# Two layers of a hybrid trunk on one core: the context tokens go through the mixers alone, ahead of the sample tokens

## The chip, the cores and the metric

The program runs on one core of a Trainium2 chip. The metric is the device time of one execution in microseconds (us). Times of one instruction are in us or ns, as stated beside them.

## What is computed

Two request groups share one set of weights: 128 context tokens and 512 sample tokens, each of width 1024. Each group goes through two layers. The groups don't read each other's tokens: the sample tokens start their scans from given states, the context tokens from zero. So the order in which the two groups run is free.

```python
def _layer(x, cond, p, lb, rot, s0):
    mod = jax.nn.silu(cond) @ p['ada_w'] + p['ada_b']
    sh1, sc1, g1, sh2, sc2, g2 = jnp.split(mod[:, None, :], 6, axis=-1)
    h = x * (1.0 + sc1) + sh1
    mix, finals = _token_mix(h, p, lb, rot, s0)
    x = _layernorm(ALPHA * x + g1 * mix, p['ln_g'][0], p['ln_b'][0])
    h = x * (1.0 + sc2) + sh2
    ffn = _peer(h, p['peer_wq'], p['peer_subkeys'], p['peer_u'], p['peer_v'])
    x = _layernorm(ALPHA * x + g2 * ffn, p['ln_g'][1], p['ln_b'][1])
    return x, finals
```

`_token_mix` projects h with one wide matrix, runs three mixers (gated DeltaNet, retention, HGRN), each in two directions over the sequence, and merges their outputs through gates and an output matrix. `_peer` is the expert part. For each token and each of 8 heads it scores 128 + 128 keys, takes the top 16 of each side, the top 16 of their 256 sums, and so 128 experts a token:

```python
        u = jnp.take(u_tab, idx, axis=0)
        act = jax.nn.gelu(jnp.einsum('prkd,pd->prk', u, xb))
        v = jnp.take(v_tab, idx, axis=0)
        return jnp.einsum('prk,prkd->pd', gate * act, v)
```

Each token needs its own 128 rows of 1024 numbers of the u table and 128 of the v table.

## The kernel before

**Tiling.** Tokens stand in five blocks of 128, one token a partition: blocks 0 to 3 are the sample, block 4 is the context. Everything is float32. A layer has two parts.

**The mixers** take all five blocks at once. Weights come in slabs of 1024x512 (2 MB) into two buffers. A projection (`products`, L773) makes 128 features at a time: 16 matmul instructions over the 512 sample columns and 16 over the 128 context columns (L780). The stages of a layer are, in order: modulation, DeltaNet projection (dnp), recurrence (dn), output (dno); retention projection (rtp), recurrence (rt), output (rto); HGRN projection (hgp), recurrence (hg), output (hgo). The recurrences take a turn for each of the five blocks. ScalarE evaluates the activation functions (L1301 and its neighbours: SiLU, then a norm's functions, then others), each kind with a table load ahead of it. The four turns of HGRN that have room carry matmuls and loads of another kind: rows of the modulation of a later use, each a 2 MB slab of `ada_w` (`CHUNKS`, `IN_TURN`, L302); in layer 0 the five turns carry 3, 3, 2, 2 and 2 rows, in layer 1 they carry 2, 2, 2, 2 and none.

Then group A (blocks 3 and 4) is merged in 24 steps (`merge_step`), gets its residual and layer norm, and its queries and key scores. The same for group B (blocks 0, 1, 2) is hidden in the expert part of the two blocks of A.

**The expert part** takes the blocks in the order A then B (`ORDER`), so e = 0 and 1 are blocks 3 and 4. For block e:
- VectorE routes (L2118 to L2190): 28 steps for each of 8 heads make the 128 indices of every token.
- GpSimd issues 128 gathers of u rows and then 128 of v rows (L2395). One gather brings one row to each of 128 partitions, 512 KB. A gather goes into a ring of row buffers and waits until its buffer is free (`need_slot`, L2368). The ring has 8 rows while the blocks of A run, since the other memory still holds group B's tiles, and 21 rows after.
- VectorE makes a dot product of each u row with its token (`dots`, L2235).
- The v rows are summed with their coefficients: three of four on TensorE, through a diagonal matrix that ScalarE makes (L1232, L1598), one of four on VectorE (L2269).
- `finish` (L2192) adds the two sums, the modulation, the residual and the layer norm. It works on one tile, `XE`, which the DMA queue of SyncE loads from a scratch tensor and stores back.

**Order.** Each engine has its own program, written out by hand, and waits on semaphores. SyncE (SP) issues every plain DMA in program order, and a wait on it holds everything behind it. GpSimd issues every gather in its program order, and a wait on it holds its later gathers and its merge adds alike. The routing, `finish` and the residual of group B are Python generators: VectorE's program takes so many steps of them after each dot product or each VectorE sum (`aside`).

## Time and profile before

| | |
|---|---|
| runs | 6471.74, 6432.04, 6452.06 us; median 6452.06 |
| span of the profiled execution | 6472.3 us |
| TensorE matmul busy | 4725.0 us, 73% |
| VectorE busy | 4026.9 us, 62% |
| GpSimd busy | 3089.2 us, 48% |
| ScalarE busy | 1249.8 us, 19% |
| moved by the DMA engines | 1620.89 MB, mean 250 GB/s, of which the gathers 1342.34 MB |

PE is TensorE's matmuls, PEld its weight loads, DVE VectorE, ACT ScalarE, POOL GpSimd. A share is that of the whole span. The kernel alternates between two kinds of stretch, twice: the mixers, and the expert part. The slices of the profile page show the alternation in the DMA engines' line, one digit for each fortieth of the span (9 is 90% or more):

```
PE   7999998987856628090879999989879564553628
DVE  2561457169778787868335614561886877879772
DMA  4001123469999999999930010225799999999997
```

The view of busy time by stretch, below, has in each row: the stretch (first and last us of it), its length, then busy us with the count of instructions of PE, PEld, DVE, ACT and POOL, then the TensorE clock that was granted (1.00 is full speed), the busy share of the core's DMA engines, and GB/s.

The times of a stage are found by the first instruction of its lines. In layer 1 the stages begin at 3313.9 (DeltaNet projection), 3457.7 (recurrence), 3729.0 (output), 3768.9 (retention projection), 3891.2 (recurrence), 3938.8 (output), 3978.7 (HGRN projection), 4120.2 (recurrence), 4331.9 (output), 4371.8 (merge A), 4500.9 (residual), 4542.1 (queries) and 4576.8 us (expert part).

### The profile page before, as it was taken

Reading aid. Unit: us, or ns where it says so; the run is one execution under the profiler, and the core shown is the slowest. Engines: PE = TensorE matmul, PEld = TensorE weight load, DVE = VectorE, ACT = ScalarE, POOL = GpSimd, SP = SyncE. Lnnn points to the kernel's source line nnn. Section 1 sums busy time; section 2 is a strip of 40 time slices with the busy share of each in tenths; the row PEclk is TensorE's granted clock in tenths of the full one; section 3 lists DMA queues with packets and bytes.
Section 4 is the critical chain, followed back from the end, with each engine's and each line's share of the span. In section 5 each row is a group of like instructions: output and inputs, shape, how many; then the busy total and the mean of one; then the engine's idle time right before and its main releaser. Section 6 shows DMA issues by size and latency. Waiting matters only on the chain. (4 is left out here: it accounts for less than half of the span.)

```text
span 6472.3 us, 53699 instructions
## 1 busy us (share of the span) xinstructions
PE 4725.0 (73%) x18289; PEld 2808.4 (43%) x18289; DVE 4026.9 (62%) x8153; ACT 1249.8 (19%) x2552; POOL 3089.2 (48%) x2828
## 2 busy tenths in 40 slices
PE   7999998987856628090879999989879564553628
PEld 3795645754323213040347956557534221221203
DVE  2561457169778787868335614561886877879772
ACT  2531232110211102020224311420112111111101
POOL 0000013037777777777700000220477777777775
PEclk8999999999978869595989999999989787776859
DMA  4001123469999999999930010225799999999997
GB/s 162 27 1 43 36 79 105 173 258 345 389 341 374 374 397 377 381 392 362 400 139 27 1 52 27 79 73 192 292 364 394 328 370 386 400 380 405 373 399 320
DMA packets 505384, 1620.89 MB, mean 250 GB/s; under 512 B 48128, under 2 KB 60566, under 8 KB 504934
## 3 DMA queue, kind: packets, MB, share of 16 engines
q0 software_dynamic: 368640, 1342.34, 54.0%
q1 hardware_dynamic: 136474, 275.12, 12.0%
q8 instruction: 149, 2.44, 0.2%
q14 instruction: 121, 0.99, 0.0%
HBM read 1603.55 MB, written 16.35 MB: 250 GB/s over the span
## 5 line engine op out<-in xcount | busy, mean ns | idle before, releaser
L1232 PE MATMUL ps<-slab,arena 128*128 128x512 f32 x896 | 403.1, 604 | 617.4 <-ACT arena L1598 611.9
L1232 PE MATMUL ps<-states,arena 128*128 128x512 f32 x1104 | 505.3, 606 | 189.0 <-ACT arena L1598 175.2
L1598 ACT ACTIVATE arena<-consts,arena 128x128 f32<-128x128 f32 x960 | 378.0, 401 | 1222.8 <-PE ps L1232 1218.5
L780 PE MATMUL ps<-hT,slab 128*128 128x512 f32 (+1 forms) x2048 | 564.9, 438 | 6.1 <-DVE arena L1779 6.1
L2395 POOL DMA_INDIRECT arena<-in_peer_u,peer_idxs x400 | 490.4, 1226 | 154.4 <-issue 98.8
L1232 PE MATMUL ps<-arena 128*128 128x512 f32 x1200 | 535.6, 595 | 9.2 <-ACT arena L1598 5.1
L1232 PEld LDWEIGHTS ps<-slab,arena 128*128 128x128 f32 x896 | 171.1, 194 | 843.7 <-issue 837.6
L1232 PE MATMUL ps<-hT,arena 128*128 128x512 f32 x544 | 244.6, 601 | 368.4 <-ACT arena L1598 367.5
L2241 DVE CUSTOM_DVE_ANT_0 arena<-arena 128x1024 f32<-128x1024 f32 x400 | 493.6, 1242 | 31.0 <-DMA arena<-in_peer_u,peer_idxs 27.8
L2395 POOL DMA_INDIRECT states<-in_peer_u,peer_idxs x300 | 354.3, 1181 | 281.0 <-PE ps L1188 149.0
L2350 POOL TENSOR_TENSOR slab<-slab,arena 128x256 f32<-128x256 f32 x140 | 156.0, 1139 | 672.1 <-ACT slab L1524 672.1
L2395 POOL DMA_INDIRECT arena<-in_peer_v,peer_idxs x400 | 409.6, 1024 | 125.9 <-issue 102.5
L1152 PE MATMUL ps<-hT,slab 128*128 128x256 f32 (+1 forms) x1536 | 435.9, 438 | 3.0 <-DVE arena L1779 3.0
L780 PEld LDWEIGHTS ps<-hT,slab 128*128 128x128 f32 x2048 | 313.6, 192 | 256.0 <-issue 256.0
L1232 PEld LDWEIGHTS ps<-states,arena 128*128 128x128 f32 x1104 | 211.1, 194 | 469.1 <-issue 463.1
L2322 POOL TENSOR_TENSOR arena<-arena,consts 128x512 f32<-128x512 f32 x20 | 25.8, 1307 | 814.4 <-DVE arena L1860 814.4
L2241 DVE CUSTOM_DVE_ANT_0 states<-states,arena 128x1024 f32<-128x1024 f32 x300 | 371.4, 1240 | 63.9 <-DMA states<-in_peer_u,peer_idxs 58.0
L2241 DVE CUSTOM_DVE_ANT_0 slab<-slab,arena 128x1024 f32<-128x1024 f32 x296 | 360.7, 1224 | 39.7 <-DMA slab<-in_peer_u,peer_idxs 29.5
L2395 POOL DMA_INDIRECT states<-in_peer_v,peer_idxs x300 | 315.8, 1053 | 115.4 <-issue 69.2
L2395 POOL DMA_INDIRECT slab<-in_peer_u,peer_idxs x296 | 327.5, 1107 | 90.2 <-issue 89.9
L1232 PEld LDWEIGHTS ps<-arena 128*128 128x128 f32 x1200 | 224.2, 190 | 308.2 <-issue 294.6
L1152 PEld LDWEIGHTS ps<-hT,slab 128*128 128x128 f32 x1536 | 296.6, 193 | 126.8 <-issue 5.2
(319 smaller groups left out, 8964.6 us busy)
## 6 DMA issues: line engine op xcount, KB each, us to landing
slab<-in_w_in SPq DMA_DIRECT2D x50, 2048.0 KB, 8.0
slab<-in_ada_w SPq DMA_DIRECT2D x23, 2048.0 KB, 8.1
arena<-in_w_branch SPq DMA_DIRECT2D x24, 1024.0 KB, 10.4
arena<-mod_scratch SPq DMA_DIRECT2D x32, 512.0 KB, 9.1
slab<-in_w_out SPq DMA_DIRECT2D x8, 2048.0 KB, 11.2
slab<-in_peer_wq SPq DMA_DIRECT2D x6, 2048.0 KB, 8.8
arena<-in_peer_u,peer_idxs POOLq DMA_INDIRECT x400, 6.4
arena<-in_peer_v,peer_idxs POOLq DMA_INDIRECT x400, 6.3
```

The source lines that it names most:

```text
L780: last = mm(bank(i0 + c, part), wt[:, k, c * P:(c + 1) * P], hT[:, k, t0:t0 + tn], start=(k == 0), stop=(k == KC - 1))
L1152: last = mm(ps[i % 2][:, 0:tn], slab_at(l, ("merge", g, m, hf))[:, k, c * P:(c + 1) * P], hT[:, k, t0:t0 + tn], start=(k == 0), stop=(k == ...
L1232: last = mm(ps[4 + half][:, :], diag[i % DIAGS], row(e, 1, j)[:, 512 * half:512 * half + 512], start=(i == 0), stop=(j == PE_SLOTS[-1]))
L1598: fn(diag[i % DIAGS], C["ident"], ACT.Copy, scale=PK["coef"][:, j:j + 1]).then_inc(diag_ready, 1)
L2241: v.tensor_tensor_reduce(out=row(e, 0, j), in0=row(e, 0, j), in1=h_block(e), scale=1.0, scalar=0.0, op0=ALU.mult, op1=ALU.add, accum_out=P ...
L2322: dn.pool.mark(g_.tensor_tensor(U["GRm"], U["GRm"], bc_mid(C[f"neg{d}"], H), ALU.add), ("GRm", d, n))
L2350: hg.pool.mark(g_.tensor_tensor(x, x, halves4(HG["k"][:, H * d:H * d + H, block_cols(n, d)], lv, d), ALU.mult), ("XK", lv, d, n))
L2395: g_.indirect_dma_start(out=row(e, table, j), out_offset=None, in_=rows_of, in_offset=bass.IndirectOffsetOnAxis(ap=PKU["idxs"][:, e * SLOT ...
```

## The change

The blocks are split into two sets, P (the context, block 4) and S (the sample, blocks 0 to 3). Each layer passes P alone through all mixers, its merge, residual and queries. Then S goes through the mixers. Every weight slab of the mixers is loaded and used once for each set.

Among the sample's mixers stands the context's expert part, e = 0:
- its routing, on VectorE: 6 of the 224 steps with each chunk of the DeltaNet projection, 3 at each level and direction of the recurrence's inversion, and the rest in the output stage;
- its 128 dot products: 44 in the retention projection ahead of the rotation, 3 after each turn of the retention, 24 in retention's output stage, 4 after each of the 12 chunks of the HGRN projection, with what is left behind them. Their ring has five rows;
- its 128 sums, now all on VectorE: 14 in HGRN's output stage, 4 after each of 24 steps of merge A, one with each step of residual A, the rest behind. Their ring has six rows.

GpSimd issues the gathers of both in its own program at the answering places (`fetch`), ahead of the dots and sums by 4 and 5 rows.

Groups are now P = (4), A = (2, 3), B = (0, 1). In the expert part e = 1 and 2 (A) run with a ring of 8 rows, e = 3 and 4 (B) with one of 22. `finish(0)` and `finish(1)` both stand among the dots of e = 2; the one tile `XE` is stored and loaded again between them.

The rows of the modulation are spread anew. Layer 0 has 4 early rows, 3 in the context's one DeltaNet turn and 3 in its one HGRN turn, and 3 in each of the four HGRN turns of the sample. Layer 1 has one row in each of the first two HGRN turns of the sample. The given states of the sample are loaded once the context's states are stored. The order of SyncE's DMAs is written anew for this.

```diff
+SETS = ("P", "S")
+SET_BLOCKS = {"P": (NS,), "S": tuple(range(NS))}
...
-        BLOCKS = {"A": (3, 4), "B": (0, 1, 2)}
-        ORDER = BLOCKS["A"] + BLOCKS["B"]
+        BLOCKS = {"P": (4,), "A": (2, 3), "B": (0, 1)}
...
+        ORDER = BLOCKS["P"] + BLOCKS["A"] + BLOCKS["B"]
...
-        IN_TURN = [(3, 3, 2, 2, 2), (2, 2, 2, 2, 0)]
...
+        DN_ROWS = {(0, "P"): 3, (0, "S"): 0, (1, "P"): 0, (1, "S"): 0}
+        IN_TURN = {(0, "P"): (3,), (0, "S"): (3, 3, 3, 3), (1, "P"): (0,), (1, "S"): (1, 1, 0, 0)}
...
+                for e in (0, 1):
+                    if e:
+                        sp.wait_ge(xe_stored, 16 * e)
+                        load_expert_block(l, e)
+                    store_expert_block(l, e)
...
+        RINGS = {("P", 0): [U3, XTRA, ST0, U0, U1], ("P", 1): [U3, XTRA, ST0, ST1, ST2, U2]}
+        for table in (0, 1):
+            RINGS["A", table] = [ST0, ST1, ST2, MROW, U3, XTRA, U2, LOW]
+            RINGS["B", table] = list(range(len(ring)))
...
+        DOTS_AT = {"rtp": 44, "rt": 3, "rto": 24, "hgp": 4}
+        SUMS_AT = {"hgo": 14, "merge": 4}
+        LEAD = (4, 5)
...
+                routes, dots0 = (routing(0, 0, R_HEADS), prompt_dots(l)) if s == "S" else ((), ())
...
+                    prompt(dots0, DOTS_AT["rtp"])
                     for c in range(2 * H):
                         w(rtp.pe, ("rot", c))
...
                     rt_tail(n)
-                    zero_state(rt, n, 1)
+                    prompt(dots0, DOTS_AT["rt"])
...
-                branch_norm(rto, 1)
+                branch_norm(rto, 1, (dots0, DOTS_AT["rto"]))
...
+                        hgp.dve.mark(ts(HG["k"][:, c - H, 0:tn], HG["k"][:, c - H, 0:tn], lb_one[:, c % H:c % H + 1], None, ALU.mult), ("k", c))
+                    prompt(dots0, DOTS_AT["hgp"])
...
-                branch_norm(hgo, 2)
+                branch_norm(hgo, 2, (sums0, SUMS_AT["hgo"]))
...
+                def mix(g, steps, many):
+
+                    mixer(l, SET_OF[g])
+                    merge[g].dve.begin()
+                    for i in range(24):
+                        merge_step(g, i)
+                        for _ in range(many):
+                            next(steps, None)
+                    merge[g].join(dve)
+                    for _ in residual(g):
+                        if many:
+                            next(steps, None)
+                    resid[g].join(dve)
+                    keys(g)
+
+                ex[0].dve.begin()
+                mix("P", iter(()), 0)
+                mix("A", sums0, SUMS_AT["merge"])
...
                 def finish_and_residual():
                     yield from finish(0)
+                    yield from finish(1)
                     yield from residual("B")
-                ex[1].dve.begin()
-                dots(1, finish_and_residual(), lambda j: 1 if j >= 6 else 0, (0, 30, 32, 34))
+                ex[2].dve.begin()
+                dots(2, finish_and_residual(), lambda j: 1 if j >= 6 else 0, (0, 40, 42, 44))
...
+                if s == "S":
+                    pool.wait_ge(routed, R_HEADS)
+                    fetch(u0, LEAD[0] + DOTS_AT["rtp"])
                 rtp.join(pool)
...
+                if s == "S":
+                    pool.wait_ge(dot_done, SLOTS)
+                    fetch(v0, LEAD[1] + SUMS_AT["hgo"])
                 hgo.join(pool)
...
+                for g in ("P", "A"):
+                    mixer(l, SET_OF[g])
+                    merge[g].pool.begin()
+                    for i in range(24):
+                        merge_step(g, i)
+                        if g == "A":
+                            fetch(v0, SUMS_AT["merge"])
```

## Rows read from the trace of the kernel before

**Rows 1.** Busy time by stretch, expert part: u half of e = 0, e = 2 in each layer.

```profile
1376.80:1618.50 241.70, 196.73 (x594) 112.83 (x594) 215.45 (x509) 14.71 (x29) 176.45 (x144) 0.95 0.96 356
2194.10:2546.00 351.90, 174.52 (x402) 77.34 (x401) 281.85 (x624) 44.84 (x107) 273.89 (x256) 0.75 1.00 387
5396.30:5743.10 346.80, 176.13 (x405) 77.33 (x404) 282.61 (x625) 44.84 (x107) 268.75 (x256) 0.75 1.01 393
```

**Rows 2.** The same view, mixers of layer 1, stage by stage; one output stage stands.

```profile
3313.90:3457.70 143.80, 134.18 (x523) 82.39 (x523) 58.71 (x82) 80.75 (x127) 0.00 (x0) 0.91 0.15 49
3457.70:3729.00 271.30, 258.97 (x2241) 255.14 (x2241) 166.19 (x241) 84.19 (x150) 25.14 (x20) 0.99 0.00 1
3768.90:3891.20 122.30, 112.09 (x352) 56.29 (x353) 18.64 (x28) 17.51 (x49) 0.70 (x1) 0.98 0.17 58
3891.20:3938.80 47.60, 43.13 (x361) 42.83 (x361) 35.77 (x51) 5.22 (x9) 11.89 (x10) 0.94 0.00 1
3938.80:3978.70 39.90, 37.45 (x148) 21.43 (x148) 15.73 (x17) 9.78 (x14) 0.00 (x0) 1.00 0.10 34
3978.70:4120.20 141.50, 139.97 (x465) 73.74 (x465) 35.29 (x79) 53.12 (x72) 0.00 (x0) 0.99 0.14 50
4120.20:4331.90 211.70, 178.68 (x1049) 126.54 (x1049) 172.31 (x298) 69.16 (x181) 76.25 (x70) 0.91 0.23 80
4371.80:4500.90 129.10, 127.50 (x576) 111.48 (x577) 10.19 (x24) 10.47 (x25) 11.58 (x16) 0.98 0.53 186
4500.90:4542.10 41.20, 30.55 (x80) 14.57 (x81) 19.87 (x24) 8.29 (x12) 0.00 (x0) 0.91 0.52 190
4542.10:4576.80 34.70, 33.18 (x146) 28.43 (x147) 20.20 (x83) 6.13 (x16) 0.98 (x1) 0.96 0.30 102
```

**Rows 3.** Timeline of PE: start us, us, engine line op out<-in shape xcount.

```profile
199.10 17.47 PE L780 MATMUL ps<-hT,slab 128*128 128x512 f32 x64
216.40 1.26 PE L875 MATMUL ps<-consts,arena 128*128 128x128 f32 x10
...
3546.43 1.95 PE L927 MATMUL ps<-arena 128*128 128x128 f32 x16
3548.22 1.11 PE L936 MATMUL ps<-arena 128*128 128x128 f32 x8
```

**Rows 4.** Timeline of ACT, the same columns: a table load and two functions.

```profile
160.06 1.28 ACT L1301 ACT_TABLE_LOAD   x1
161.35 0.63 ACT L1301 ACTIVATE arena<-arena 128x512 f32<-128x512 f32 x1
161.89 0.29 ACT L1302 ACTIVATE arena<-arena 128x128 f32<-128x128 f32 x1
```

**Rows 5.** Busy time by stretch, single HGRN turns with three, two and no rows.

```profile
891.20:947.00 55.80, 46.82 (x233) 26.63 (x234) 34.46 (x62) 16.74 (x41) 17.34 (x14) 0.88 0.33 114
1045.60:1088.00 42.40, 37.13 (x218) 24.84 (x217) 34.63 (x61) 13.81 (x36) 15.62 (x14) 0.96 0.29 100
4293.40:4331.90 38.50, 27.12 (x187) 26.16 (x186) 34.49 (x58) 11.06 (x32) 12.39 (x14) 0.82 0.00 0
```

**Rows 6.** Timelines of POOL and DVE: the first gather, the first dot product.

```profile
1376.85 1.11 POOL L2395 DMA_INDIRECT states<-in_peer_u,peer_idxs  x1 [74.57 <-PE ps L1188]
...
1384.31 1.22 DVE L2241 CUSTOM_DVE_ANT_0 states<-states,arena 128x1024 f32<-128x1024 f32 x1 [9.78 <-DMA states<-in_peer_u,peer_idxs]
1385.46 0.08 DVE L2241 DVE_READ_ACCUMULATOR2_ANT arena<- 128x1 f32 x1
```

**Rows 7.** Groups of instructions: dots and VectorE sums; busy us, mean ns | idle before.

```profile
L2241 DVE CUSTOM_DVE_ANT_0 arena<-arena 128x1024 f32<-128x1024 f32 x400 | 493.6, 1242 | 31.0 <-DMA arena<-in_peer_u,peer_idxs 27.8 <-DVE peer_idxs L2175 1.8
L2269 DVE SCALAR_TENSOR_TENSOR arena<-arena 128x1024 f32<-128x1024 f32 x94 | 120.8, 1285 | 163.5 <-DMA arena<-in_peer_v,peer_idxs 163.3
```

**Rows 8.** Timeline of DVE, routing: the first instruction of a head and the next.

```profile
4551.69 0.29 DVE L2104 MAX8 arena<-arena 128x8 f32<-128x128 f32 x1 [8.40 <-ACTq L1563]
4562.37 0.29 DVE L2104 MAX8 arena<-arena 128x8 f32<-128x128 f32 x1 [0.18 <-DVE peer_idxs L2175]
```

More of the change, by code:

```diff
@@ new lines, in _ @@
+                load_slabs(l, ("dn", "P", 2), ("hgg", "P"))
+                if l == 0:
+                    late = FIRST_ROW[l, "S"]
+                    sp.wait_ge(row_summed, late)
+                    sp.dma_start(mod_dram[0, :, EARLY * 512:STATIC_ROWS * 512], EARLY_ROWS[:, EARLY * 512:STATIC_ROWS * 512]).then_inc(rows_stored, 16)
+                    stored += 16
+                first = names.index(("merge", "P", 0, 0))
+                for name in names[first:first + 4]:
+                    load_slab(l, name)
@@ L833, in _ @@
+                for b in range(nb):
+                    to_features(mods1, b, b - 1 if b else None, XIN[s][:, b, :])
+                if s == "P":
+                    pe.wait_ge(params_loaded, 80)
+                    mods1.pe.mark(nc.tensor.transpose(ps[3][:, 0:63], rows[0:63, :], C["ident"][0:63, 0:63]), "rowsT")
                 mods1.join(pe)
@@ L837, in _ @@
                 pe.wait_ge(wba_loaded, 16)
-                for b in range(NB):
+                for b in range(nb):
                     for k in range(KC):
@@ L1131, in hg_turn @@
                         w(hg.dve, ("qg", d, n))
-                        output(hg, HGU[d], 2, d, n, heads(block_of(VTOK, n, d)))
+                        output(hg, HGU[d], 2, d, n, heads(block_of(VTOK, n, d, s)))
                 hg.pe.begin()
-                for n in range(NB):
+                for n in range(nb):
                     hg_turn(n)
@@ L1138, in _ @@
                 hgo.pe.begin()
-                branch_out(hgo, "hgg")
+                branch_out(hgo, ("hgg", s))
                 hgo.join(pe)
+            for l in range(DEPTH):
                 def merge_step(g, i):
@@ L1529, in _ @@
                 hg.act.begin()
-                for n in range(NB):
+                for n in range(nb):
                     hg_turn(n)
@@ L1535, in _ @@
                 hgo.join(act)
+            for l in range(DEPTH):
                 def gate_step(g, i):
@@ new lines, in _, with routing, gate_step @@
+            ROUTE_STEPS = 28
+            def routing(e, first, last):
+                for r in range(first, last):
+                    if e < 2:
+                        dve.wait_ge(scored, R_HEADS * e + r + 1)
+                    for step in range(ROUTE_STEPS):
+                        route_step(e, r, step)
+                        yield
+            def gate_step(e, step):
+                dk = ex[e].dve
+                K = pk(e)
+                fv3 = fvs_of(e).rearrange("p (r k) -> p r k", k=TOPK)
+                g3 = K["gate"].rearrange("p (r k) -> p r k", k=TOPK)
+                if step == 0:
+                    dk.mark(tt(g3, fv3, fv3[:, :, 0:1].broadcast_to([P, R_HEADS, TOPK]), ALU.subtract), "tops")
+                elif step == 1:
+                    w(ex[e].act, "gexp")
+                    dk.mark(v.tensor_reduce(K["gs"], g3, AX.X, ALU.add), "gsum")
+                elif step == 2:
+                    w(dk, "gsum")
+                    dk.mark(v.reciprocal(K["gs"], K["gs"]), "grec")
+                else:
+                    w(dk, "grec")
+                    dk.mark(tt(g3, g3, bc_last(K["gs"], TOPK), ALU.mult), "gate")
@@ L2083, in merge_step @@
                     st.dve.mark(tt(out, ps[2 + i % 2][:, 0:COLS[g]], sig, ALU.mult), ("gp", i))
-                merge["A"].dve.begin()
-                for i in range(24):
-                    merge_step("A", i)
-                merge["A"].join(dve)
-                for _ in residual("A"):
-                    pass
-                resid["A"].join(dve)
-                peq["A"].dve.begin()
-                peq["A"].dve.mark(v.memset(PK["keys"], 0.0), "kz")
-                w(peq["A"].dve, "kz")
@@ L2180, in _ @@
-                ROUTE_STEPS = 28
-                def routing(e, first, last):
-                    for r in range(first, last):
-                        if e == 0:
-                            dve.wait_ge(scored, r + 1)
-                        for step in range(ROUTE_STEPS):
-                            route_step(e, r, step)
-                            yield
                 def finish(e):
                     dk = ex[e].dve
-                    acc = PK["acc"]
-                    dve.wait_ge(axpy_done, added(e, DVE_SLOTS[-1]))
+                    acc = pk(e)["acc"]
@@ L2291, in _ @@
                 resid["B"].join(dve)
-                sums(1)
-                for e in range(2, NB):
+                sums(2)
+                for e in range(3, NB):
                     ex[e].dve.begin()
```

1537 lines of the change are left out of this document (825 added, 712 removed).

## The prediction

> **What bounds the kernel now.** I read the busy shares of the page first, those of the table above: no engine is busy all the time, so an average says nothing, and the question is which engine is full in which stretch. The busy times by stretch of the expert part [rows 1] show one answer there: in a full-ring block (e = 2) the DMA share is 1.00 and GpSimd, VectorE and TensorE have slack. 256 gathers take 351.9 us, 1.375 us each: the DMA engines set the pace, and a block that leaves this part takes that time with it. The same table for the mixers of layer 1 [rows 2] shows another answer: TensorE is busy 90 to 99% of nearly every stage, the DMA share is 0.00 to 0.53, and VectorE is busy a tenth to four fifths. The change moves a fifth of the work of the first kind into stages of the second kind. So three sums are needed: what leaves the expert part, what the mixers cost when 128 context tokens run apart from 512 sample tokens, and what the moved work does to the stages that it is put among.
>
> **What leaves.** The expert part had two blocks on a ring of 8 rows (the first one's u half: 241.7 us) and three on the large ring; it keeps two on each. The gain is one block of the large ring a layer: 352 us in layer 0 and 347 in layer 1 [rows 1], 699 in all.
>
> **What splitting the tokens costs.** Where TensorE streams columns, splitting is free: two chunks of 32 matmuls (16 of 512 columns, 16 of 128) take 17.30 us, so 8.65 each, and 16 matmuls of 128 columns take 1.79 [rows 3]; the sample pass keeps 6.86 a chunk and the context pass has 1.79. What is not free is each stage's fill, drain and ScalarE chain, which the sample tokens' columns covered. Stage by stage, from [rows 2] (combined time; sample pass, being the combined time less the context's columns; context pass):
> DeltaNet projection 143.8; 119; 64. In the context pass ScalarE sets the pace: each of eight chunks needs three table loads, 1.30 us from a load's start to its function's start, and five functions of 128 columns at about 0.31 [rows 4]: 5.5 us a chunk where TensorE needs 1.79. Eight are 44, and the other four, the start and the end about 20 (an estimate from the same rows). Plus 39.
> DeltaNet recurrence 271.3, five turns of 54: 218 and 62 (a turn and 8 to fill and drain, an estimate). Plus 9.
> Three output stages of 39.9 (one row stands for all): 32.7 each, and 11, 13 and 11. Plus 14.
> Retention projection 122.3: 101 and 32. Plus 11. Retention 47.6: 39.5 and 15. Plus 7. HGRN projection 141.5: 113, and 44 for the context, two table loads a chunk. Plus 16.
> The context's merge is 24 steps of 24 matmuls, 64 us at the rate of [rows 3], plus 8 for the first slabs, which come late because the stage before is short: 72. It is new on the path: before, these columns stood in the A and B merges, and A keeps two blocks while B is hidden by gathers. The residual is 29 (two blocks took 41.2, of which a block's products are 13.7), the queries 21 (8 times 1.79 and the 7 that 34.7 leaves beyond its own columns). Together 122. The weights loaded twice cost nothing by themselves: a slab of 2 MB takes 6 us at the rate of the merge stage (186 GB/s at a share of 0.53), under the 7.2 of TensorE's four chunks; without that cover it would be 1 or 2 us a slab.
> That is 218 a layer. The modulation rows move too. A turn of HGRN with three rows takes 55.8, with two 42.4, and the last without rows 38.5 [rows 5]. Layer 0 gets three in each of five turns and three more in a context turn of DeltaNet (21 us of matmuls): 283 and 21 for 240, plus 64. Layer 1 keeps two: about 193 for 211.7, minus 18. So the context pass costs 282 in layer 0 and 200 in layer 1. Bounds: 25 a layer less if the fills overlap better, 30 more if slabs come late.
>
> **What the moved work does among the sample's mixers.** A gather is used 7.46 us after its issue, though nothing queued before it [rows 6]. A dot product is 1.24 plus 0.08, a sum 1.285 [rows 7]. The context's dot products have a ring of five rows: 7.46, a dot and the wake-up (0.3) make 9.06 a round, 1.8 us a row, more than the dot itself.
> The Trainium skill ("DMA: Bandwidth & Descriptors", section "Anatomy of one DMA — SWDGE (gpsimd) path") fits such a DMA with 2.0 us plus bytes over 436e3, which would make 3.2 us of this 512 KB; this trace disagrees with 7.46. By the page's figure the ring would turn faster than VectorE's 1.33 a dot and the two places below marked (ring) would come to 15 less a layer.
> Routing of 8 heads is 84 us of VectorE (10.5 a head, [rows 8]); 72 of its 224 steps stand in the projection, where VectorE has room, and 36 in each turn of DeltaNet, where it is busy 33 of 54: 13.5 in an idle time of 21, but in groups ahead of copies that TensorE waits for. I take 8 (0 to 20).
> 44 dots in the retention projection: 3 to start, five rows ready at 1.33, 39 at 1.8: 80 us, while TensorE needs 83 to reach the rotation: 2. Three dots in each retention turn: 7.2 plus 4.0 of VectorE where TensorE needs 8 to 9: 10. 24 dots in the retention output: 13 to the norm, 6.7, 19 at 1.8, and 4 for the products behind them: 58, where TensorE and the join need 33: 25 (ring). Four a chunk in the HGRN projection: 7.2 against 6.86, 12 times: 4 (ring).
> The sums have six rows, 1.5 us each. 14 in the last output stage: 4. Four in each step of merge A: VectorE 0.42 plus 5.5 a step against TensorE's 5.3 is little, but the DMA engines have no room: the stage's own transfers are 0.53 of 129 us, 68, of which 8 go to the context's pass, and 96 gathers at 1.375 are 132: 192 us for 129, plus 63. From both sides: 13 if VectorE alone decides, 75 if the share stays at the 0.96 of the first expert block [rows 1]. I take the DMA sum, since that block mixes slabs and gathers in the same way. 18 sums in the residual (25 us in a chain of 41 whose VectorE is busy 20): 14.
> In the expert part the one XE tile is now stored and loaded again between two finishes of one loop of dots; queued behind that wait are the other dots, and behind these GpSimd's gathers. Two round trips of 7.5 less three dots and their steps: 8. Merge B is narrower: minus 4.
> Sum 134 a layer.
>
> **The sum.** Layer 0: 282 + 134 - 352 = +64. Layer 1: 200 + 134 - 347 = -13. Together +51 on the profiled span of 6472.3, which stands at the upper end of the runs (median 6452.06, a factor 0.9969): 6523 there, 6503 in the runs.
>
> **The rivals.**
> The moved work hides (faster). If slabs and gathers share the DMA engines without loss, merge A is VectorE's 142 us, the ring places shrink and routing costs nothing: 51 instead of 134 a layer, 166 less, 6338. For it: the share of 0.53 and VectorE's 10 busy us of 129. Against it: 0.96 at 356 GB/s where both run.
> The ring sets the mixers' pace (slower). Slab loads may stand ahead of gathers and lengthen the round trip. Each us more is 0.2 on 106 dots, 21 us a layer, and as much as half of that again in the sums; it decides from about 8.6 a round, where four rows outlast a chunk of 6.86, and it is at 9.06 without any load. At 12.6 the dots cost 2.5 each: 22, 13 and 34 more in the three stages and 10 in the merge, 158 in all: 6660. Against it: the stages' own DMA share is 0.10 to 0.17.
> ScalarE's switches (slower). The context pass repeats about 53 table loads a layer outside any cover (24 in each of the two projections, the rest in retention and the gates); if a switch held the engine for twice its load of 1.28, it would be 68 a layer more: 6639. [rows 4] show the function starting 0.01 us after the load. The Trainium skill ("ScalarE: Activation LUTs", section "What ACT_TABLE_LOAD costs") has 1283 ns for the load and about 1380 ns of drain on top; by it the sum would be 73 a layer more, 6649. The trace agrees with the load's 1.28 and shows no drain behind it.
>
> **How the numbers follow.** Forecast 0.55 (own range 6440 to 6560), ring 0.22, hidden work 0.15, switches 0.02, and 0.06 for a context pass that is off by more than its bounds, to either side. About 1% (65 us) is what a measurement of this kernel can tell from no change: above 6516 is slower, below 6388 faster. The forecast's centre is 0.8% up, so of its 0.55 I put 0.33 within 1%, 0.20 slower, 0.02 faster. The rest adds 0.04, 0.26 and 0.15: faster 0.17, same 0.37, slower 0.46. The range for 8 in 10 reaches halfway into both rivals: 6390 to 6640.
>
> **What would show it.** Right: gathers between the two projections' ends with a DMA share near 0.8, merge A of the samples at 180 to 200 us with a share above 0.9 and TensorE waiting for VectorE; a DeltaNet projection of the context near 64 us with ScalarE full; retention's output stage near 58; about 415 us from a layer's start to the first sample product in layer 1. The expert part must be one block of about 350 us shorter. Wrong: merge A near 140 (then faster), or a retention projection over 95 us (then the ring, slower), or a context pass over 450 in layer 1.

## The result, and the profile after

The changed kernel takes 6433.32 us (median of 18 runs) where the kernel before takes 6464.67 (18 runs): a ratio of 0.9946, with an interval of 0.9931 to 0.9961. It is 0.5% faster; 6503 and a loss of 0.8% were forecast. That is within the 1% that the prediction called no change, and on the faster side. The profiled execution has a span of 6428.7 us against 6472.3, 43.6 us less: 12 us more than lie between the medians, since single executions differ by that much and more.

The page of the changed kernel, busy us by engine (the table ahead of the prediction has those of before):

```profile
PE 4543.8 (71%) x18943; PEld 2913.9 (45%) x18943; DVE 4299.2 (67%) x8613; ACT 1383.8 (22%) x2712; POOL 3177.5 (49%) x2860
```

Busy time by stretch, with the columns of [rows 1], of the expert part after: u half of e = 1 and block e = 3 of layer 0, the same of layer 1, and the u half of e = 2 of layer 1:

```profile
1764.90:2004.00 239.10, 157.98 (x594) 127.66 (x594) 208.79 (x509) 12.22 (x29) 188.09 (x144) 0.84 0.96 361
2574.40:2920.80 346.40, 173.37 (x400) 76.97 (x399) 281.86 (x625) 44.85 (x107) 267.12 (x257) 0.75 1.00 391
4877.80:5116.10 238.30, 156.86 (x594) 127.73 (x594) 208.76 (x509) 12.18 (x29) 187.87 (x145) 0.85 0.97 361
5703.90:6049.00 345.10, 172.53 (x398) 75.80 (x397) 281.03 (x624) 44.84 (x107) 267.07 (x256) 0.75 1.00 392
5298.50:5527.10 228.60, 75.46 (x242) 47.84 (x240) 185.70 (x297) 20.29 (x33) 166.20 (x128) 0.66 0.92 330
```

A block of the large ring is what it was, 256 gathers at a DMA share of 1.00. There are two of them a layer and not three.

The same view of layer 1's mixers, which answers to [rows 2]: first the context alone (DeltaNet projection, merge, queries), then the sample (DeltaNet recurrence, retention projection, retention output, HGRN projection, merge A, residual):

```profile
3308.50:3371.00 62.50, 38.55 (x234) 36.13 (x235) 23.20 (x80) 53.98 (x91) 0.00 (x0) 0.75 0.51 187
...
3591.90:3668.60 76.70, 66.66 (x577) 66.14 (x577) 7.00 (x24) 7.93 (x25) 7.26 (x16) 0.96 0.85 307
...
3697.70:3719.10 21.40, 19.79 (x145) 18.67 (x144) 10.18 (x11) 5.28 (x16) 0.00 (x0) 0.92 0.41 142
...
3841.60:4062.50 220.90, 209.31 (x1792) 203.87 (x1793) 171.40 (x396) 67.23 (x120) 20.24 (x16) 0.99 0.01 1
...
4094.20:4195.40 101.20, 90.98 (x209) 39.02 (x209) 72.60 (x118) 15.83 (x41) 52.11 (x44) 0.99 0.81 298
...
4237.90:4300.00 62.10, 32.52 (x81) 15.10 (x81) 44.91 (x67) 8.56 (x10) 31.69 (x27) 0.77 0.72 257
4300.00:4420.10 120.10, 113.48 (x257) 49.28 (x257) 87.42 (x161) 49.55 (x61) 53.01 (x43) 0.97 0.68 245
...
4602.80:4784.70 181.90, 138.97 (x577) 115.80 (x577) 130.10 (x117) 10.48 (x25) 126.53 (x109) 0.90 1.00 387
4784.70:4844.90 60.20, 34.52 (x82) 16.43 (x83) 44.77 (x47) 8.29 (x12) 20.86 (x17) 0.73 0.65 238
```

The reader is to see three things. ScalarE is busy 53.98 of 62.50 us in the context's projection. The DMA share of the sample's projections has gone from 0.17 and 0.14 to 0.81 and 0.68: there the moved gathers run beside TensorE at its usual pace. And merge A, 129.1 us before, takes 181.9 with a DMA share of 1.00 at 387 GB/s.

With the first instruction of each stage as its start, the 43.6 us come apart like this (us, after less before, in the profiled executions; the forecast by the terms of its sum). Before, the expert part begins with the first gather of e = 0, after with that of e = 1:

| part | forecast, layer 0 | measured | forecast, layer 1 | measured |
|---|---|---|---|---|
| ahead of the DeltaNet projection | 0 | -12.1 | 0 | -15.4 |
| DeltaNet projection | 39 | 31.8 | 39 | 35.0 |
| DeltaNet recurrence (layer 0 with three rows of the modulation) | 38 | 28.8 | 17 | 7.3 |
| three output stages | 43 | 48.0 | 43 | 49.4 |
| retention projection | 13 | 11.6 | 13 | 10.6 |
| retention recurrence | 17 | 7.1 | 17 | 6.9 |
| HGRN projection | 20 | 24.2 | 20 | 21.9 |
| HGRN recurrence | 43 | 37.7 | -18 | -28.1 |
| context's merge, residual, queries | 122 | 129.5 | 122 | 127.2 |
| transposes ahead of the sample's pass | 0 | 6.1 | 0 | 6.2 |
| merge A | 63 | 57.1 | 63 | 52.8 |
| residual A to the expert part's first gather | 14 | 18.3 | 14 | 19.0 |
| that gather to the layer's end | -348 | -378.1 | -343 | -346.4 |
| sum | 64 | 10.0 | -13 | -53.6 |

### The profile page after: what moved, and what is told of

It reads as the page before. It is cut to its first block, busy times and chain, and to the rows that moved or that the text cites. A ratio compares the mean times of both kernels' runs of the same rounds, so it can differ in the third digit from the quotient of the medians.

```text
span 6428.7 us, 56156 instructions
## 1 busy us (share of the span) xinstructions
PE 4543.8 (71%) x18943; PEld 2913.9 (45%) x18943; DVE 4299.2 (67%) x8613; ACT 1383.8 (22%) x2712; POOL 3177.5 (49%) x2860
## 4 chain that ended last, share of the span: by engine, by line
PE 43%; POOL 17%; DVE 16%; DMA 11%; issue 8%; ACT 4%; SPq 0%; DVEq 0%; ACTq 0%; POOLq 0%
PE ps L1348 17%; POOL arena L2526 7%; PE ps L908 6%; POOL states L2526 4%; POOL slab L2526 3%; DVE arena L1985 3%; DMA arena<-in_peer_v,peer_idxs 3%; PE ps L883 3%; DMA arena<-in_peer_u,peer_idxs 2%; DMA states<-in_peer_v,peer_idxs 2%; PE ps L1050 2%; PE ps L1062 2%; DVE states L1985 2%; POOL hT L2526 2%; PE ps L1267 1%
## 5 line engine op out<-in xcount | busy, mean ns | idle before, releaser
L2526 POOL DMA_INDIRECT arena<-in_peer_u,peer_idxs x604 | 729.7, 1208 | 528.2 <-DVE arena L1985 251.6
L1985 DVE CUSTOM_DVE_ANT_0 arena<-arena 128x1024 f32<-128x1024 f32 x604 | 736.7, 1228 | 129.1 <-DMA arena<-in_peer_u,peer_idxs 125.3
L2526 POOL DMA_INDIRECT arena<-in_peer_v,peer_idxs x522 | 557.5, 1068 | 229.7 <-issue 126.0
L908 PE MATMUL ps<-hT,slab 128*128 128x512 f32 (+1 forms) x2048 | 589.5, 450 | 21.9 <-DVE arena L2273 14.5
L2526 POOL DMA_INDIRECT states<-in_peer_v,peer_idxs x390 | 428.6, 1099 | 205.3 <-issue 81.8
L1715 ACT ACTIVATE arena<-consts,arena 128x128 f32<-128x128 f32 x768 | 302.4, 401 | 979.5 <-PE ps L1348 976.1
L1348 PE MATMUL ps<-slab,arena 128*128 128x512 f32 x552 | 246.2, 602 | 358.6 <-ACT arena L1715 357.1
L908 PEld LDWEIGHTS ps<-hT,slab 128*128 128x128 f32 x2048 | 329.4, 203 | 274.4 <-issue 261.6
L2005 DVE SCALAR_TENSOR_TENSOR arena<-arena 128x1024 f32<-128x1024 f32 x220 | 286.4, 1309 | 240.3 <-DMA arena<-in_peer_v,peer_idxs 240.1
L1267 PEld LDWEIGHTS ps<-hT,slab 128*128 128x128 f32 x2304 | 408.1, 203 | 74.6 <-DMA slab<-in_w_in 18.5
L1275 PE MATMUL ps<-arena 128*128 128x256 f32 (+1 forms) x1152 | 282.5, 395 | 171.4 <-DVE arena L2380 170.6
L1348 PEld LDWEIGHTS ps<-arena 128*128 128x128 f32 x1176 | 220.1, 190 | 302.8 <-issue 282.9
L1348 PE MATMUL ps<-hT,arena 128*128 128x512 f32 x288 | 132.2, 608 | 299.7 <-ACT arena L1715 299.4
## 6 DMA issues: line engine op xcount, KB each, us to landing
arena<-in_w_branch SPq DMA_DIRECT2D x36, 1024.0 KB, 18.3
```

The costliest lines, as they stand in the source:

```text
L908: last = mm(bank(i0 + c, s), wt[:, k, c * P:(c + 1) * P], hT[:, k, 0:tn], start=(k == 0), stop=(k == KC - 1))
L1267: last = mm(ps[i % 2][:, 0:tn], slab_at(l, ("merge", g, m, hf))[:, k, c * P:(c + 1) * P], hT[:, k, t0:t0 + tn], start=(k == 0), stop=(k == ...
L1275: last = mm(ps[2 + i % 2][:, 0:tn], slab_at(l, ("branch", g, m, hf))[:, k, c * P:(c + 1) * P], BT[g][:, m * H + k, :], start=(k == 0), sto ...
L1348: last = mm(ps[4 + half][:, :], diag[i % DIAGS], row(e, 1, j)[:, 512 * half:512 * half + 512], start=(i == 0), stop=(j == PE_SLOTS[-1]))
L1715: fn(diag[i % DIAGS], C["ident"], ACT.Copy, scale=PK["coef"][:, j:j + 1]).then_inc(diag_ready, 1)
L1985: v.tensor_tensor_reduce(out=row(e, 0, j), in0=row(e, 0, j), in1=h_block(e), scale=1.0, scalar=0.0, op0=ALU.mult, op1=ALU.add, accum_out=p ...
```

## The experiments

The theory after the result: the moved work is paid in few places, and what paces each place is what the prediction said (ScalarE in the context's projections, the ring for the dot products, the DMA engines in merge A); the forecast's sign fell with terms that are small beside the two sums of 700 us that cancel. The rival: one of the mechanisms is wrong, and the stage times agree by chance. The first five kernels change one size or place each, the others follow the theory to a faster kernel. The experiments of a single run are read by their stages.

**Nothing of the context's dots and sums among the mixers.** All dots behind the HGRN projection, all sums behind the queries:

```diff
-        DOTS_AT = {"rtp": 44, "rt": 3, "rto": 24, "hgp": 4}
-        SUMS_AT = {"hgo": 14, "merge": 4}
+        DOTS_AT = {"rtp": 0, "rt": 0, "rto": 0, "hgp": 0}
+        SUMS_AT = {"hgo": 0, "merge": 0}
```

> The context still goes first and alone, but none of its 128 dot products and 128 sums stands among the sample's mixers: all dots stand behind the HGRN projection, all sums behind merge A, residual and queries. Theory (the interleaving hides most of the block): a layer loses what the places cost now, about 3 us in the retention, 29 in its output stage, 7 in the HGRN projection, 5 in HGRN's output, 57 in merge A and 19 in the residual, 120 in all, and pays 128 dots at 1.8 us and 128 sums at 1.5, 425. So 305 more a layer, about 7040 us. Rival (the moved work is hardly hidden, its price has only moved): the places become free again and the sum is within 100 us of the changed kernel, 6430 to 6530.

6996.59 us, 563 above the changed kernel's median. Layer 1's HGRN projection (its first 109 us as before, then the dots) and merge A:

```profile
4540.70:4861.20 320.50, 110.09 (x256) 48.52 (x256) 187.65 (x321) 49.44 (x61) 155.19 (x123) 0.68 0.64 225
...
5039.40:5165.50 126.10, 124.55 (x576) 109.33 (x576) 10.18 (x24) 10.47 (x25) 11.63 (x17) 1.00 0.46 168
```

The interleaving hides 283 us a layer. The places become free as expected: retention recurrence 42.5 to 36.9, its output 62.1 to 31.7, HGRN's output 37.8 to 31.7, merge A 181.9 to 126.1, residual 60.2 to 41.5. In one piece the dots cost about 208 us (320.5 less about 113 that the stage needs without them, the prediction's figure), 1.62 each, and the sums 180 (the stretch from the queries to the first sum on TensorE goes from 282.9 to 463.2), 1.41 each. The theory had 1.8 and 1.5. The rival, work that is hardly hidden, is excluded.

**The routing in one piece too.** On top of the first experiment, all of the routing stands in DeltaNet's output stage:

```diff
-                    prompt(routes, 6)
...
-                            prompt(routes, 3)
+                            pass
```

> As the first experiment (no dot product and no sum among the sample's mixers), and the context's routing too stands in one piece, in DeltaNet's output stage. So the sample's mixers stand as they are with nothing among them. Theory (split stages cost the combined time less the context's columns; routing among them costs 8 us a layer): DeltaNet projection 112 to 115, recurrence 212 to 218, output 33 plus 84 of routing, and the stages behind as in the first experiment. Against that experiment 70 to 78 us a layer more, 7135 to 7155 us. Rival (routing among the projection and the recurrence delays TensorE as much as it saves): the recurrence near 195, and less than 50 us a layer more.

7125.71 us, 129 above the first experiment. Layer 1's recurrence and output stage of the sample:

```profile
4190.90:4407.40 216.50, 206.85 (x1793) 203.78 (x1793) 132.21 (x192) 67.39 (x120) 20.20 (x16) 0.99 0.01 1
4407.40:4505.30 97.90, 30.52 (x81) 14.49 (x81) 85.44 (x331) 8.56 (x10) 2.84 (x3) 0.67 0.08 26
```

The output stage pays 66 us for the routing, and the recurrence gets 4.9 back (3.4 in layer 0), the projection 1.5 in layer 1 and nothing in layer 0. So the routing among DeltaNet's instructions costs 3 to 6 us a layer, where 8 was taken. In one piece it costs 64 a layer more, a little less than the 70 to 78 expected. The recurrence at 216.5 bears out the 218 of the split. The rival's 195 is excluded.

**Five rows instead of six for the sums:**

```diff
-        RINGS = {("P", 0): [U3, XTRA, ST0, U0, U1], ("P", 1): [U3, XTRA, ST0, ST1, ST2, U2]}
+        RINGS = {("P", 0): [U3, XTRA, ST0, U0, U1], ("P", 1): [U3, XTRA, ST0, ST1, ST2]}
```

> The ring of the context's sums has five rows instead of six. Theory (the DMA engines set the pace of merge A): merge A of the sample stays at 182 to 186 us, since a row comes only every 1.9 us there and five rows cover 9.5; the whole kernel is within 15 us of the changed one. Rival (the ring's round trip sets the pace: 11.4 us over six rows): 2.28 us a row, merge A 219 us, the kernel 70 to 90 us slower.

6441.73 us, and merge A of layer 0 and of layer 1:

```profile
1480.80:1680.40 199.60, 145.53 (x577) 119.87 (x577) 133.21 (x119) 10.48 (x25) 133.04 (x109) 0.86 0.95 355
4616.10:4811.50 195.40, 140.60 (x576) 116.58 (x577) 133.50 (x120) 10.48 (x25) 132.81 (x109) 0.89 0.97 366
```

Neither side is right. Merge A is 13 us longer, not 0 and not 35, and its DMA share falls below 1. With six rows the DMA engines are the bound (0.99 and 1.00 in the two layers), with five the ring has its part in it: 96 rows in 195 to 200 us are 2.05 us a row, or about 10.3 us a round of five. The two limits lie side by side. The 9.5 us that were to cover it were too few.

**Four rows instead of five for the dots:**

```diff
-        RINGS = {("P", 0): [U3, XTRA, ST0, U0, U1], ("P", 1): [U3, XTRA, ST0, ST1, ST2, U2]}
+        RINGS = {("P", 0): [U3, XTRA, ST0, U0], ("P", 1): [U3, XTRA, ST0, ST1, ST2, U2]}
```

> The ring of the context's dot products has four rows instead of five. Theory (the round trip of 9.06 us over the ring sets the pace of the dots outside merge A): 2.27 us a row for 1.81. Retention's output stage 62 to 71 us, retention projection 101 to 113, the HGRN projection 120 to 120 to 135: 25 to 40 us a layer, 50 to 80 in all. Rival (the DMA engines, at a share of 0.7 to 0.8, or VectorE set it): within 10 us of the changed kernel.

6517.77 us. Retention's output stage in layer 1:

```profile
4306.20:4373.60 67.40, 32.48 (x81) 14.97 (x81) 44.85 (x67) 8.56 (x10) 33.18 (x27) 0.73 0.72 247
```

The retention projection goes from 101.2 to 110.7, the recurrence from 42.5 to 44.4, the output from 62.1 to 67.4, the HGRN projection from 120.1 to 127.5: 24 us in layer 1 and 21 in layer 0, a little below the 25 to 40 expected. The rival's 10 us for the whole kernel are excluded: the ring has a part in the pace of the dots. It isn't alone in it. In the retention projection of layer 1 a dot starts every 1.86 us once the rows that were ready are used (39 steps from the fifth dot to the last), and every 2.14 with four rows (40 steps from the fourth), not 2.27. In the changed kernel, then in this one:

```profile
4101.54 1.22 DVE L1985 CUSTOM_DVE_ANT_0 arena<-arena 128x1024 f32<-128x1024 f32 x1
...
4174.05 1.23 DVE L1985 CUSTOM_DVE_ANT_0 arena<-arena 128x1024 f32<-128x1024 f32 x1 [1.46 <-DMA arena<-in_peer_u,peer_idxs]
...
4157.26 1.22 DVE L1985 CUSTOM_DVE_ANT_0 arena<-arena 128x1024 f32<-128x1024 f32 x1
...
4243.06 1.23 DVE L1985 CUSTOM_DVE_ANT_0 arena<-arena 128x1024 f32<-128x1024 f32 x1 [1.57 <-DMA arena<-in_peer_u,peer_idxs]
```

That is 9.3 us a round of five and 8.6 a round of four. While these dots run, the DMA engines are nearly full with five rows and less so with four (busy time by stretch, in the same order):

```profile
4101.50:4174.00 72.50, 72.50 (x170) 32.11 (x169) 48.08 (x80) 6.45 (x11) 47.97 (x42) 1.00 0.94 345
4157.30:4243.00 85.70, 78.15 (x183) 34.27 (x181) 49.41 (x82) 13.42 (x37) 50.81 (x42) 0.97 0.90 312
```

The stage's mean share of 0.81 doesn't show that. The rest of this run's distance stands mainly in u halves of the expert part, which vary from execution to execution (below).

**Two sums a step in merge A instead of four:**

```diff
-        SUMS_AT = {"hgo": 14, "merge": 4}
+        SUMS_AT = {"hgo": 14, "merge": 2}
```

> Two sums instead of four after each step of merge A; the 48 left stand behind the residual. Theory (merge A is full of transfers, and a gather costs there what it costs elsewhere): merge A 184 to about 131 us, where TensorE bounds it, and the 48 sums cost 1.5 us each behind it, 72: 15 to 25 us a layer slower, 30 to 50 in all. Rival (contention makes a gather dearer in merge A than elsewhere): 10 to 20 us a layer faster.

6452.94 us. Merge A in both layers:

```profile
1479.30:1608.10 128.80, 126.25 (x576) 110.55 (x577) 74.28 (x72) 10.47 (x25) 89.32 (x63) 0.99 0.94 352
4615.90:4744.90 129.00, 126.39 (x577) 110.69 (x577) 74.32 (x72) 10.47 (x25) 89.33 (x63) 0.99 0.94 353
```

TensorE bounds merge A again, with a granted clock of 0.99, and 48 sums a layer cost it 2.7 us (126.1 to 126.2 without any). The 48 left cost 57 us behind it (the stretch from the queries on goes from 283 to 340), since they begin under the queries. By the stages this is 3 us slower in layer 0 and 8 in layer 1: the theory's sign, less than its size, and not the gain of 10 to 20 of the rival. So merge A is nearly full at two sums a step (a DMA share of 0.94), and from there a gather costs there about what it costs behind.

**The context's finish among the sums of e = 1.** It stood ahead of the finish of e = 1 among the dots of e = 2; the one tile had to be stored and loaded between them. ScalarE's two functions of its layer norm go behind the 80th diagonal of e = 1:

```diff
+                def routing_and_finish():
+                    yield from routing(2, 0, R_HEADS)
+                    yield from finish(0)
...
-                        aside = routing(e + 1, 0, R_HEADS)
+                        aside = routing_and_finish() if e == 1 else routing(e + 1, 0, R_HEADS)
...
                 def finish_and_residual():
-                    yield from finish(0)
                     yield from finish(1)
...
-                dots(2, finish_and_residual(), lambda j: 1 if j >= 6 else 0, (0, 40, 42, 44))
+                dots(2, finish_and_residual(), lambda j: 1 if j >= 6 else 0, (0, 30, 32, 34))
...
+                        if e == 1 and i == 79:
+                            layernorm_act(ex[0], "ln")
...
-                layernorm_act(ex[0], "ln")
```

> The context block's finish stands among the sums of e = 1, behind the routing of e = 2, instead of among the dots of e = 2 ahead of the finish of e = 1. Theory (the u half of e = 2 is VectorE's, and the one XE tile makes it wait): its 212 us in layer 0 and 227 in layer 1 lose 8.7 us of instructions and, in layer 1, up to 14 us of waits for the tile's round trip, while the sums of e = 1 have VectorE to spare (126 us of 180): 10 to 25 us a layer, 6383 to 6413. Rival (the gathers on eight rows pace that half): no change, within 10 us.

6419.16 us, ratio 0.9909 (0.9876 to 0.9943). In the changed kernel VectorE's longest waits in the u half of e = 2, layer 1 (engine, line, what for; us, times, longest), are those of the tile and its modulation, the second and the fourth of these:

```profile
DVE arena L1985 <- DMA arena<-in_peer_u,peer_idxs: 10.3, 19, 1.4
DVE arena L2398 <- DMA arena<-mod_scratch: 9.4, 1, 9.4
DVE states L1985 <- DMA states<-in_peer_u,peer_idxs: 7.9, 14, 1.0
DVE arena L1841 <- DMA x_scratch<-arena: 4.8, 1, 4.8
```

The same half with the early finish, in layer 0 and layer 1:

```profile
2192.70:2390.80 198.10, 76.04 (x243) 48.27 (x241) 177.37 (x286) 17.24 (x29) 150.33 (x129) 0.70 0.97 372
5292.00:5497.50 205.50, 75.71 (x241) 47.96 (x239) 177.99 (x288) 17.23 (x29) 156.96 (x128) 0.67 0.97 358
```

213.0 and 228.6 became 198.1 and 205.5; the v half of e = 1 took 4 and 7 us of it back, where ScalarE waited 6.4 us for VectorE with the diagonals behind it. Net 11 and 16 us, as the theory had it. This is clear of the spread: the half took 213 to 231 us in all nine profiles of the changed kernel and its variants that lack the edit, and 198 to 206 in the three that have it. The median is 14 us below the changed kernel's, short of the 6383 to 6413 expected.

**ScalarE's functions grouped in the context pass.** The 128 columns of eight chunks fit into the tiles that hold two chunks of the sample. So all SiLU and squares come first, then one logarithm and one exponential over four chunks at a time; in the HGRN projection all sigmoids, then the exponentials:

```diff
+            if s == "P":
+                return ps[6 + c // 4][:, c % 4 * P:c % 4 * P + P]
             return ps[6 + c % 2][:, 0:SET_TOKENS[s]]
...
+                if s == "P":
+                    for half in (0, 1):
+                        w(dnp.pe, ("nrm", 4 * half + 3))
+                        dnp.act.mark(fn(DN["rn"][:, half, :], ps[6 + half][:, :], ACT.Ln, bias=NRM["eps"]), ("ln", half))
+                    for half in (0, 1):
+                        w(dnp.act, ("ln", half))
+                        dnp.act.mark(fn(DN["rn"][:, half, :], DN["rn"][:, half, :], ACT.Exp, scale=-0.5), ("rn", half))
...
+                if s == "P":
+                    for d in DIRS:
+                        w(hgp.dve, ("xf", 2 * H - 1 + H * d))
+                        part = HG["G"][:, H * d:H * d + H, 0:tn]
+                        hgp.act.mark(fn(part, part, ACT.Exp, scale=-1.0), ("ex", 2 * H - 1 + H * d))
```

> In the context pass alone ScalarE's functions are grouped: in the DeltaNet projection all SiLU, then one logarithm and one exponential over four chunks at a time; in the HGRN projection all sigmoids, then the exponentials. Theory (ScalarE's table loads pace these two stages): the DeltaNet projection of the context goes from 62.5 us to about 38, its HGRN projection from 43 to about 30: 37 us a layer, 74 in all, about 6360 us. Rival (the slab loads or VectorE's five-tap convolution, 1.8 us a chunk, pace them nearly as much): 55 and 40 us, 20 us in all.

6371.72 us, ratio 0.9836 (0.9793 to 0.9880). One chunk of the changed kernel on ScalarE's timeline (start us, us), from one SiLU load to the next:

```profile
3332.83 1.28 ACT L1434 ACT_TABLE_LOAD   x1
3334.12 0.31 ACT L1434 ACTIVATE arena<-arena 128x128 f32<-128x128 f32 x1
3334.53 0.31 ACT L1498 ACTIVATE arena<-arena 128x128 f32<-128x128 f32 x1
3334.85 1.28 ACT L1441 ACT_TABLE_LOAD   x1
3336.15 0.37 ACT L1441 ACTIVATE arena<-ps,consts 128x128 f32<-128x128 f32 x1
3336.53 1.28 ACT L1443 ACT_TABLE_LOAD   x1
3337.83 0.31 ACT L1443 ACTIVATE arena<-arena 128x128 f32<-128x128 f32 x1
3338.04 0.26 ACT L1488 ACTIVATE arena<-ps 128x128 f32<-128x128 f32 x1
3338.32 1.28 ACT L1434 ACT_TABLE_LOAD   x1
```

5.49 us a chunk, three loads and five functions, with almost nothing between them. With the grouping, the context's DeltaNet projection and HGRN projection of layer 1:

```profile
3298.90:3339.60 40.70, 30.95 (x234) 30.27 (x235) 22.83 (x74) 21.50 (x56) 0.00 (x0) 0.84 0.79 290
3464.40:3502.30 37.90, 29.34 (x208) 24.61 (x208) 11.44 (x39) 15.38 (x36) 0.00 (x0) 0.95 0.62 220
```

62.5 to 40.7 and 43.3 to 37.9 (62.6 to 41.3 and 43.0 to 36.5 in layer 0): 55 us in all by the stages, where 74 were expected. ScalarE is no longer the pace of either; TensorE is busy 31 of 41 and 29 of 38 us. The HGRN projection is where the theory was too large: 43 us were not ScalarE's alone. The rival's 20 us are excluded.

**Four v rows ahead of the HGRN recurrence:**

```diff
+                if s == "S":
+                    fetch(v0, EARLY_SUMS)
...
-                    fetch(v0, LEAD[1] + SUMS_AT["hgo"])
+                    fetch(v0, LEAD[1] + SUMS_AT["hgo"] - EARLY_SUMS)
```

> The first four v rows of the context are gathered ahead of the HGRN recurrence instead of behind it. Theory (from HGRN's output stage to the end of merge A the DMA engines are full, and the recurrence leaves them at a share of 0.09 to 0.33): four rows less at 1.375 us, about 5 us a layer, 10 in all. Rival (other waits take it up): no change.

6428.10 us, ratio 0.9935 (0.9908 to 0.9961): not to be told from the changed kernel. The stage shows it: HGRN's output goes from 37.8 to 34.9 in layer 0 and to 32.2 in layer 1, and merge A moves by -2.6 and +0.9. So 5 us a layer, as worked out, and too little for the runs.

**All three edits:**

> The three edits together: early finish, grouped tables in the context pass, four early rows. Theory (they stand in different stages and add): 105 to 130 us below the changed kernel, 6300 to 6330 us. Rival (what one stage gives the next takes back): less than 70.

6359.40 us, ratio 0.9818 (0.9770 to 0.9865). Each stage has about what it had in the single experiment (41.4 and 41.3 us, 36.3 and 38.0, 198.1 and 205.8, 35.3 and 34.1). That is 98 us in these stages, of which the v half of e = 1 takes 10 back and merge A 1: 87 in all. The medians lie 74 apart, less than the 105 to 130 of the expectation, whose terms for the HGRN projection and the finish were too large, and hardly above the 70 of the rival. By the stages the edits add; layer 0's u half of e = 4, 11 us longer in this profile, is most of the distance between 87 and the 75 by which the spans differ.

**The same with ScalarE's part five diagonals later and five early rows (the last two rows of the sums' ring change places for it), beside the changed kernel again:**

> The three edits together, with ScalarE's part of the early finish five diagonals later (it waited 6.4 us for VectorE, and diagonals behind it) and five early rows instead of four. Theory (by the stages of the single experiments): early finish 27, grouped tables 55, early rows 10 to 13 us: 92 to 97 us below the changed kernel, about 6338, ratio to the kernel before 0.979 to 0.982. Rival: what the runs of the three together gave so far, 74 below, 6359.

> The changed kernel again, beside the one above on the same chip: 6425 to 6440 us, ratio 0.993 to 0.996.

6368.32 us, ratio 0.9835 (0.9809 to 0.9861), and 6438.51, ratio 0.9952 (0.9933 to 0.9971). The expected 6338 is missed; the rival's 6359 is nearer. The two details bring nothing that can be seen: the v half of e = 1 takes 188.9 and 194.3 us, where it took 187 with the part five diagonals earlier. On one chip and with the same runs of the kernel before, the three edits are 1.2% below the change alone, and 1.6 to 1.8% below the kernel before.

## Why the prediction was right and wrong

**What bounds the kernel** was read rightly: a large-ring block is 345 to 346 us at a DMA share of 1.00, and the gathers that left it run beside TensorE in the projections at its usual pace.

**The split** was right in its parts. Without the HGRN recurrence, which the prediction sums over both passes, its stages of the context pass add up to 374 us; in layer 1 they took 372. ScalarE's 5.5 us a chunk is 5.49 in the timeline. The residual's 29 is more than its two figures make (41.2 less 13.7 is 27.5), and it measured 29.1. Too large was what it took for the two recurrences (10 us each a layer, with the routing and the dots in them), and the HGRN recurrence of layer 1 came out 28 us less than before, not 18. Left out were the sample's own transposes, 6 us a layer.

**The moved work** was right in its sum: about 130 us of it were forecast among the mixers and the residual, and layer 1's stages of the sample lie about 131 above those of the routing experiment (with the 113 for the HGRN projection, and without the 66 that the routing takes in DeltaNet's output there). The DMA engines bound merge A as taken: 182 and 186 us where 192 were worked out, TensorE waiting 27 us there for VectorE's products. Retention's output stage was 62 where 58 stood: behind the five rows that were ready, its dots started every 1.89 us, and those of the retention projection every 1.83 to 1.86, where the sum had 1.8. The routing cost 3 to 6 and not 8; against this the residual took 19 and not 14.

**The rivals.** That the moved work hides is excluded by merge A (142 us would have been VectorE's). The ring is a limit, one row less costs 21 to 24 us a layer, and its round in retention's stages is 9.1 to 9.5 us, near the 9.06 of the sum and far from the 12.6 that the rival was priced with; in one piece it was about 8.3 (1.65 a dot behind the first five). ScalarE's switches cost the load and no more: the 5.49 us of a chunk are filled by three loads of 1.28 and five functions of about 0.31. The Trainium skill ("ScalarE: Activation LUTs", section "What ACT_TABLE_LOAD costs") adds a drain of about 1380 ns to each load; no run here shows one. Taking 23 loads and 12 functions out of the context's DeltaNet projection gave 21.5 us of the stage; ScalarE had 32 us less to do there.

**The steps that failed** are two, and both stand outside the argument over the mechanism. The first is the term "what leaves". It priced the block from one profile, where layer 0's large-ring blocks took 351.9 and 355.8 us [rows 1 has the first], and nearly everything else in that part as unchanged. From the first gather to the layer's end the gain was 378.1 us in layer 0 and 346.4 in layer 1, 724.5 for the 691 of the sum. Nearly all of the 33 us are layer 0's: the four blocks that stayed took 26 us less there than in the profile before, the two on the large ring 9 each, and the 4 us forecast for the tile less merge B don't show. The u half of a large-ring block is not the same from one execution to the next: that of e = 3 took 173.3 to 193.7 us in the 24 cases of the twelve profiles of the changed kernel and its variants, mostly 173 to 181, and above 189 in four; two profiles of the changed kernel itself have 173.9 and 189.7 in layer 1. So a block's term has an uncertainty of 10 to 20 us, which the bounds of the sum didn't hold. What lengthens such a half stays open, and that the 26 us are this spread is likely but not shown: there is one profile of the kernel before.

The second is a step that was left out: what lies ahead of a pass. From the store of layer 0's last block to layer 1's first projection, before:

```profile
3274.67 0.32 SPq L492 DMA_DIRECT2D x_scratch<-arena  x1
...
3298.74 1.23 DVE L1689 TENSOR_TENSOR arena<-arena 128x1024 f32<-128x1024 f32 x1 [23.81 <-DMA arena<-mod_scratch]
...
3310.86 1.97 PE L799 MATMUL ps<-consts,arena 128*128 128x128 f32 x8 [0.42 <-DVE arena L1691]
```

and after:

```profile
3284.73 0.32 SPq L514 DMA_DIRECT2D x_scratch<-arena  x1
...
3302.91 1.23 DVE L2033 TENSOR_TENSOR arena<-arena 128x1024 f32<-128x1024 f32 x1 [4.47 <-DMA arena<-mod_scratch]
...
3305.54 1.94 PE L894 MATMUL ps<-consts,arena 128*128 128x128 f32 x8 [31.53 <-DVE small L2091]
```

Before, five blocks and four modulation tiles are loaded (24.1 us from the store to the first modulation) and five blocks are modulated and transposed one after the other (12 us to the last). After, it is one block: 18.2 us, and 2.6. The projection begins 39.2 us behind the store before and 23.8 after. At the program's start the same saves 12.1 us. Together 27.5 us that no term had.

These two, 33 and 27.5 us, are more than the 51 of the forecast's loss; the split's and the moved work's small misses are the rest of the 95 us between forecast and profile. No mechanism turned the sign: two sums of 700 us cancelled, and the forecast stood on their difference. The measured 6433 lies below the forecast's own 6440 to 6560, and inside the 6390 to 6640 only because that range reached toward the rival of hidden work, which the runs exclude: that it holds is luck.

**The list of signs** held in the main: the first sample product of layer 1 stands 417 us behind the layer's start, for the 415 named. The DMA share from the retention projection to the end of HGRN's is 0.69, not near 0.8. And the list named a retention projection over 95 us as a sign of the ring, while the sum itself had 103 for it. It is 101.2 with the dots and 101.1 without them (first experiment).

## What to carry to other kernels

When a part is taken out of a batch and run alone, price its ScalarE chain and regroup it: here the functions of a fifth of the tokens cost as many table loads as those of all, and grouping them gave more than the whole change. Idle DMA time hides gathers only up to the stage's own limit: two a step cost merge A 2.7 us, and the two beyond them cost there nearly what they cost elsewhere. Read that limit while the moved work runs, and not from the stage's mean (0.94 against 0.81 in the retention projection). And where a forecast is the difference of two large sums, list the edges (what is loaded and transposed ahead of the first stage) and take the spread of the largest term from more than one stretch.

## What the runs showed of the hardware that was not expected

Dot products that find their rows ready start every 1.15 us, less than the 1.22 of the instruction and the 0.08 of its read-out added, which the prediction had as 1.33:

```profile
4254.33 1.22 DVE L1985 CUSTOM_DVE_ANT_0 arena<-arena 128x1024 f32<-128x1024 f32 x1
4255.47 0.08 DVE L1985 DVE_READ_ACCUMULATOR2_ANT arena<- 128x1 f32 x1
4255.47 1.22 DVE L1985 CUSTOM_DVE_ANT_0 states<-states,arena 128x1024 f32<-128x1024 f32 x1
```

From issue to use a gather took 7.46 us on an idle queue [rows 6]. A round of a five-row ring, with the dot or sum in it, was about 8.3 us with no other transfers beside it, 9.1 to 9.5 in retention's stages among the weight slabs, and about 10.3 in merge A.
